# Searching PEER experts head by head for all token tiles, with three of five tiles' gates scattered into device memory

### What does this kernel compute?

```python
q = (xb @ w_q).reshape(blk, PEER_HEADS, 2, PEER_HALF)
s = jnp.einsum('thpd,phkd->thpk', q, sub_keys).astype(jnp.float32)
sv, si = lax.top_k(s, PEER_TOPK)
cand = sv[:, :, 0, :, None] + sv[:, :, 1, None, :]
cand_idx = si[:, :, 0, :, None] * N_KEYS + si[:, :, 1, None, :]
top_s, top_pos = lax.top_k(cand.reshape(blk, PEER_HEADS, PEER_TOPK * PEER_TOPK), PEER_TOPK)
idx = jnp.take_along_axis(cand_idx.reshape(...), top_pos, axis=-1)
g = jax.nn.softmax(top_s, axis=-1)
u = u_tab[idx]
v = v_tab[idx]
act = jax.nn.gelu(jnp.einsum('thkd,td->thk', u, xb).astype(jnp.float32), approximate=False)
return jnp.einsum('thk,thkd->td', (g * act).astype(xb.dtype), v)
```

### What does the change do?

Heads are now the outer loop: in eight groups of eight blocks each, one head's two halves are projected, scored and searched for all five tiles, and its 16 experts chosen, so that the choice of every tile is spread over blocks 0 to 63. Tile 2's gates are also scattered and added in device memory (NS = 3: 384 indirect DMAs a layer instead of 256, the table to be cleared grows from 256 to 384 tokens), and the one-hot path keeps only the 64 tokens of tile 3 (8 batches). GpSimd scatters 16 DMAs a tile as soon as a head is chosen, tiles in turn. The wait at block 112 stays. The diff, cut to its core:

```diff
@@ -65,18 +65,17 @@
 NQ = TD // QT
 PT = TT // QT
 BT = 8
-FIND, PLAIN, BATCHES = 16, 4, TT // BT
-PER_TILE = PLAIN + BATCHES
-NS = 2
+PER_HEAD, PLAIN, BATCHES = 8, 4, TT // BT
+NS = 3
 SQ = NS * PT
-ONES = FIND + (NS + 2) * BT
-LAST = (TD - (NP - 1) * TT) // BT
-TAIL = ONES + (NP - 1 - NS) * PER_TILE + PLAIN + LAST
+ONES = PER_HEAD * PH
+LAST = (TD - NS * TT) // BT
+TAIL = ONES + PLAIN + LAST
 READY = NK - 16
...
-SHARES = ((0, SQ // 2), (SQ // 2, SQ), (SQ, (SQ + NQ) // 2), ((SQ + NQ) // 2, NQ))
+SHARES = ((0, PT), (PT, 2 * PT), (2 * PT, SQ), (SQ, NQ))
...
-        is_b = s.sb("is_b", [TT, PH, TOPK])
-        ra = s.sb("ra", [TT, PH, TOPK])
-        rb = s.sb("rb", [TT, PH, TOPK])
-        pick = s.sb("pick", [TT, PH * TOPK, TOPK])
+        cand = s.sb("cand", [TT, NT, NCAND])
+        crest = s.sb("crest", [TT, NT, NCAND])
+        best = s.sb("best", [TT, NT, TOPK])
+        expd = s.sb("expd", [TT, NT, TOPK])
+        pos = s.sb("pos", [TT, NT, TOPK], U32)
+        part = s.sb("part", [TT, NT, TOPK], U32)
+        shift = s.sb("shift", [TT, 2, NT, TOPK], U32)
+        is_b = s.sb("is_b", [TT, NT, TOPK])
...
@@ -1701,33 +1701,23 @@
                 for n in range(2, LOAD):
                     load(n, n)
 
-                def find(i, b, slabs_left=True):
-                    n = 4 * i + b
-                    if slabs_left:
-                        wait(sp, slab_split, n + 3)
-                        sp.dma_start(slab[:, b % 2], wq[bass.ds(n + 4, 1)].rearrange("o p k m -> (o p) k m")
-                                     ).then_inc(slab_landed[b % 2], 16)
-                    load(n + LOAD, b + LOAD)
-                    store(n, b)
-
-                with sp.Fori(0, HP // 4 - 1) as i:
-                    for b in range(4):
-                        find(i, b)
-                for b in range(4):
-                    find(HP // 4 - 1, b, False)
+                for n in range(ONES):
+                    load(n + LOAD, n + LOAD)
+                    store(n, n)
+                    s_next = 2 * (n // PER_HEAD) + 3 + n % PER_HEAD
+                    if n % PER_HEAD in (1, 2) and s_next < HP:
+                        sp.wait_ge(slab_split, s_next - 1)
+                        sp.dma_start(slab[:, s_next % 2], wq[s_next]).then_inc(slab_landed[s_next % 2], 16)
...
-                for t in range(NP - 1 - NS):
-                    tile(t, BATCHES)
-                tile(NP - 1 - NS, LAST)
+                tile(0, LAST)
...
@@ -1811,9 +1799,8 @@
 
                 def scatter(t, h):
 
-                    if h == 0:
-                        pool.wait_ge(at_ready, t + 1)
-                    else:
+                    pool.wait_ge(at_ready, h + 1)
+                    if h:
                         pool.wait_ge(scattered[t], 16 * TOPK * h)
                     for n in range(TOPK * h, TOPK * h + TOPK):
                         pool.indirect_dma_start(
@@ -1823,11 +1810,9 @@
                         ).then_inc(scattered[t], 16)
 
                 pool.wait_ge(a["gates_cleared"][layer], 16 * FILLS)
-                for step in range(PH + 2):
-                    if step < PH:
-                        scatter(0, step)
-                    for h in ((), (), (0,), (1,), (2,), (3,), (4,), (5,), (6,), (7,))[step]:
-                        scatter(1, h)
+                for h in range(PH):
+                    for t in range(NS):
+                        scatter(t, h)
...
@@ -1914,41 +1899,37 @@
                 pe.wait_ge(keys_landed, 16)
                 pe.wait_ge(q_cleared, 1)
                 scores(0, 0)
-                project(2, 2)
+                hidden(1, 1, (1,))
                 scores(1, 1)
-                hidden(1, 1, (1,))
-                for b in range(2, 4):
-                    project(b + 1, b + 1)
-                    scores(b, b)
-                    hidden(b, b)
-                with pe.Fori(1, HP // 4 - 1) as i:
-                    for b in range(4):
-                        project(4 * i + b + 1, b + 1)
-                        scores(4 * i + b, b)
-                        hidden(4 * i + b, b)
...
+
+                def search(h, first=0, last=False):
+                    for b in range(first, PER_HEAD):
+                        hidden(PER_HEAD * h + b, b)
+                        if b == 0:
+                            scores(2 * h + 1, 1)
+                        if b == PER_HEAD - 2 and not last:
+                            project(2 * h + 2, 0)
+                        if b == PER_HEAD - 1 and not last:
+                            project(2 * h + 3, 1)
+                            scores(2 * h + 2, 0)
+
+                search(0, 2)
+                with pe.Fori(1, PH - 1) as h:
+                    search(h)
+                search(PH - 1, 0, True)
 
...
 
-                for t in range(NP - 1 - NS):
-                    tile(t, BATCHES)
-                tile(NP - 1 - NS, LAST)
+                tile(0, LAST)
...
@@ -2037,51 +2018,37 @@
                 copy_q(0, 0)
                 high(2, 2)
 
...
-                for n in range(FIND, ONES):
-                    high(n + LOW, n + LOW)
+                for n in range(ONES):
+                    h, b = n // PER_HEAD, n % PER_HEAD
+                    high(n + LOW, n + LOW, behind_gelu=True)
+                    if n == 1:
+                        copy_q(1, 1)
+                    if b == 0 and h:
+                        copy_q(2 * h + 1, 1)
+                    if b == PER_HEAD - 1 and h + 1 < PH:
+                        copy_q(2 * h + 2, 0)
+                    if b in (1, 2) and h + 1 < PH:
+                        slab_top(2 * h + 1 + b, 1 + b)
                     gelu(n, n)
-                    if n % 8 == 4:
-                        exponentials((n - FIND) // 8)
...
-                v.wait_ge(idx_made, made + 2)
-                v.tensor_scalar(h_idx[:], pair_of[:], token[:], None, ALU.add).then_inc(idx_ready, 1)
-                v.wait_ge(idx_ready, 1)
-                choose(NS + 1, NS, FIND + 8 * NS + 8, STEPS * (NS + 1))
+                def search(s, chain):
+
+                    sc, p = score, s % 2
+                    v.wait_ge(score_ready, s + 3)
+                    for t in range(NT):
+                        ins = v.max(values[:, p, t, 0:8], sc[:, t])
+                    chain(ins)
+                    for t in range(NT):
+                        v.max_index(topi[:, p, t, 0:8], values[:, p, t, 0:8], sc[:, t])
+                        ins = v.match_replace(rest[:, t], values[:, p, t, 0:8], sc[:, t], NEG)
+                        if t == NT - 1:
+                            ins.then_inc(score_free, 1)
+                    v.wait_ge(score_free, s + 2)
+                    for t in range(NT):
+                        ins = v.max(values[:, p, t, 8:16], rest[:, t])
+                    chain(ins)
+                    for t in range(NT):
+                        ins = v.max_index(topi[:, p, t, 8:16], values[:, p, t, 8:16], rest[:, t])
+                    chain(ins)
+                    chain(v.tensor_copy(ranks[:, p].rearrange("t n r -> t (n r)"), topi[:, p].rearrange("t n r -> t (n r)")))
...
+                def choose(h, piece, chain):
+
+                    if piece == 0:
+                        v.tensor_tensor(cand[:, :, 0:CANDA * 16].rearrange("t n (x y) -> t n x y", y=16),
+                                        bc(values[:, 0, :, 0:CANDA], 3, 16), bc(values[:, 1], 2, CANDA), ALU.add)
+                        chain(v.tensor_tensor(cand[:, :, CANDA * 16:NCAND].rearrange("t n (x y) -> t n x y", y=4),
+                                              bc(values[:, 0, :, CANDA:16], 3, 4), bc(values[:, 1, :, 0:4], 2, CANDB), ALU.add))
+                        for t in range(NT):
+                            ins = v.max(best[:, t, 0:8], cand[:, t])
+                        chain(ins)
...
+                    elif piece == 4:
+                        equal(chain, ra)
+                        weigh(chain, 0)
...
+                    elif piece == 7:
+                        v.wait_ge(exped, h + 1)
+                        chain(v.tensor_reduce(total[:], expd[:], AX.X, ALU.add))
+                        chain(v.reciprocal(total[:], total[:]))
+                        chain(v.tensor_tensor(gate[:], expd[:], bc(total[:], 2, TOPK), ALU.mult))
+                        f = slice(TOPK * h, TOPK * h + TOPK)
+                        v.tensor_copy(gate_s[:, :, f], gate[:, 0:NS])
+                        v.tensor_copy(low_i[:], found[:, 0, 0:NS])
+                        chain(v.scalar_tensor_tensor(pair_at[:], found[:, 1, 0:NS], float(SQ * GB * QT), bc(place[:], 2, TOPK),
+                                                     ALU.mult, ALU.add))
+                        v.tensor_single_scalar(low_i[:], low_i[:], GB - 1, ALU.bitwise_and)
+                        chain(v.scalar_tensor_tensor(pair_at[:], found[:, 0, 0:NS], float(NK * SQ * QT), pair_at[:],
+                                                     ALU.mult, ALU.add))
```

(232 more changed lines are left out.)

63 lines of the change are left out of this document (removed).

### What did one profiled run look like?

The page is one execution under the profiler, slowest core; times in us unless marked ns, Lnnn a source line. Parts: engine busy times, 40 slices in busy tenths (PEclk is TensorE's granted clock), DMA queues, the critical chain, the costliest instruction groups (busy, mean ns, idle before and its releaser), DMA issues. The chain is left out here.

```text
span 3937.5 us, 70283 instructions
## 1 busy us (share of the span) xinstructions
PE 3785.4 (96%) x25721; PEld 3545.3 (90%) x25721; DVE 2489.7 (63%) x4757; ACT 1098.4 (28%) x1445; POOL 1508.2 (38%) x1121
## 2 busy tenths in 40 slices
PE   8878899999999999999999989999999999999998
PEld 8764689999999998999998679999999998999997
DVE  3542357787752247878886947788763225888786
ACT  2211243233332222222213344233332222222222
POOL 0001000078888425444420000028888815444441
PEclk9878899999999999999999999999999999999999
DMA  7245433255676569988874323246577657988984
GB/s 263 75 142 222 159 108 112 97 137 130 166 171 150 157 187 253 269 260 262 262 218 166 113 73 110 95 124 137 135 177 168 138 174 214 270 261 261 257 266 128
DMA packets 346186, 695.50 MB, mean 177 GB/s; under 512 B 116993, under 2 KB 176514, under 8 KB 345666
## 3 DMA queue, kind: packets, MB, share of 16 engines
q1 hardware_dynamic: 221890, 563.33, 44.7%
q0 software_dynamic: 124160, 130.48, 16.6%
HBM read 559.66 MB, written 133.40 MB: 176 GB/s over the span
## 5 line engine op out<-in xcount | busy, mean ns | idle before, releaser
L1819 POOL DMA_INDIRECT summed_gates<-experts_over_s_gate_s,experts_over_s_at_gate x512 | 905.9, 1769 | 972.4 <-DVE experts_over_s_at_gate L2264 801.8
L1884 PE MATMUL ps<-peer_xh,experts_ul 128*128 128x260 f32 x4096 | 1163.0, 284 | 0.0
L1886 PE MATMUL ps<-peer_xh,experts_uh 128*128 128x260 f32 x4096 | 1159.6, 283 | 0.0
L1885 PE MATMUL ps<-experts_over_x_xl,experts_uh 128*128 128x260 f32 x4096 | 1158.2, 283 | 0.0
L2105 DVE TENSOR_TENSOR experts_ul<-experts_u,experts_uh 128x1024 fp32r<-128x1024 f32 x512 | 626.8, 1224 | 694.2 <-ACT experts_uh L1999 691.5
L1999 ACT ACTIVATE experts_uh<-experts_u 128x1024 fp32r<-128x1024 f32 x512 | 540.4, 1056 | 964.4 <-PE ps L1966 725.8
L1884 PEld LDWEIGHTS ps<-peer_xh,experts_ul 128*128 128x128 f32 x4096 | 774.9, 189 | 0.0
L1885 PEld LDWEIGHTS ps<-experts_over_x_xl,experts_uh 128*128 128x128 f32 x4096 | 771.1, 188 | 0.0
L1886 PEld LDWEIGHTS ps<-peer_xh,experts_uh 128*128 128x128 f32 x4096 | 771.0, 188 | 0.0
L1964 PE MATMUL ps<-experts_over_a_ah,experts_ul 128*128 128x448 f32 x2048 | 751.4, 367 | 10.2 <-DVE experts_over_a_al L2332 10.2
L1965 PE MATMUL ps<-experts_over_a_al,experts_uh 128*128 128x448 f32 x2048 | 750.0, 366 | 0.0
(11 more groups left out here) (391 smaller groups left out, 4739.1 us busy)
## 6 DMA issues: line engine op xcount, KB each, us to landing
experts_u<-peer_u SPq DMA_DIRECT2D x256, 512.0 KB
experts_u<-peer_v SPq DMA_DIRECT2D x256, 512.0 KB
hidden<-experts_act SPq DMA_DIRECT2D x256, 260.0 KB, 2.1
experts_act<-hidden SPq DMA_DIRECT2D x256, 224.0 KB, 6.1
experts_over_b_g<-summed_gates SPq DMA_DIRECT2D x64, 512.0 KB, 5.8
gates<-experts_over_b_g SPq DMA_DIRECT2D x48, 512.0 KB, 3.3
experts_over_b_g<-gates SPq DMA_DIRECT2D x64, 384.0 KB, 6.9
mla_ct<-cache POOLq DMA_DIRECT2D x64, 320.0 KB, 7.0
```

What stands on the lines that cost most here:

```text
L1819: pool.indirect_dma_start(out=summed_gates.rearrange("(n o) -> n o", o=1), out_offset=bass.IndirectOffsetOnAxis(ap=at_gate[:, t, n:n + 1], ...
L1884: pe.matmul(o, ul[:, b % 4, c], xh[:, c, h, 0:TH], start=(c == 0), stop=False)
L1885: pe.matmul(o, uh[:, b % 4, c], xl[:, c, h, 0:TH], start=False, stop=False)
L1886: mm = pe.matmul(o, uh[:, b % 4, c], xh[:, c, h, 0:TH], start=False, stop=(c == KC - 1))
```

### How fast was the old version?

| | |
|---|---|
| median of 3 runs | 3931.05 us (3930.86 to 3934.01) |
| the profiled execution: time, span | 3939.15 us, 3937.5 us |
| TensorE busy | 3785.4 us (96%) |
| VectorE busy | 2489.7 us (63%) |
| ScalarE busy | 1098.4 us (28%) |
| GpSimd busy | 1508.2 us (38%) |
| 512 scatters of gates, GpSimd | 905.9 us, 1769 ns each |

### Faster or slower?

New time over old: 1.0029, so close to no change.

Over 14 runs of each, the changed kernel took 3944.17 us (3932.48 to 3952.94) against 3931.61 us (3928.34 to 3935.13) before: a ratio of 1.0029, 95% interval 1.0020 to 1.0039. It is slower by 12.6 us: the direction was forecast, but the loss is less than a fifth of the 69 us that 4000 us would have been, and the time lies near the low end of the range (3935 to 4045 us). Its profiled execution took 3947.11 us, with a span of 3945.5 us.

The account below looks back on a forecast made before the run. TensorE was taken to bound the stage; 31 us saved against a stall near 67 us gave +36 us a layer, 72 us for both, less a little for landing waits: 4000 us, 8 times in 10 between 3935 and 4045.

Parts of the forecast that it names:

- What TensorE saves: In each layer, 16 of 24 one-hot batches at 2.0 us leave TensorE's path: 31 us, block 112 at about 1325 us.
- When the scatters start: GpSimd's first scatter moves from 798 us to about 618 us, about 70 us after a start near 548 us.
- the stall: TensorE stops near 1348 us behind SyncE's wait at block 112 and goes on at 1415 us: near 67 us.
- That SyncE's wait stops TensorE after four more blocks: SyncE holds back u's loads at block 112; TensorE runs four more blocks, resuming about 8 us after the last scatter lands.
- VectorE's search by heads would fit beside the blocks: VectorE's load of one head, some 52 us of 60, should just fit beside TensorE's blocks.
- How long the scatters take: On GpSimd, 384 scatters at some 2.05 us each take 787 us and end near 1405 us.
- the net: TensorE's saving against its stall at block 112: +36 us a layer, 72 us for both layers.
- The forecast's strongest case for a faster kernel: GpSimd scatters at 1.55 plus 0.3 us end near 1330 us, in time: 3870 us; faster by over 0.2%, chance 0.12.

### Why the direction was right and the size was not

**The main cause of the outcome.** The change makes a layer's gates wait for 384 scatters of GpSimd instead of 256, and SyncE waits for the last of them at block 112 before it loads u for the blocks behind. They ended 46 us after block 112 was stored, TensorE had four blocks in hand and stood still for 32.6 us in each layer, and worked at half clock for some us behind it (3.2 us lost). The one-hot matmuls taken off TensorE gave 29.8 us. That is +5.8 us in one layer and +5.3 us in the other; the kernel went from 3931.61 to 3944.17 us, ratio 1.0029 (1.0020 to 1.0039). With the wait moved from block 112 to block 120 alone, and every scatter kept, the kernel took 3876.0 us, 0.9843 of the kernel before (0.9805 to 0.9882): no stall, and 57 of the 60 us that the removed matmuls are worth in two layers.

**What TensorE saves: right.** 31 us a layer were expected for 16 one-hot batches at 2.0 us; counted from the stage's start, block 112 was stored 29.8 us earlier (782.5 us instead of 812.4 us, to rounding).

**When the scatters start: right.** 70 us behind the stage's start were expected, 70.5 us were measured. But the forecast took 548 us for that start and added the scatters to it, while its time for block 112 came from a trace in which the stage started at 543.5 us; this made the stall 4.5 us too long.

**That SyncE's wait stops TensorE after four more blocks: right.** TensorE stopped 22.3 us after block 112's store (23 expected), and came back 8.7 us after the last scatter's end (10 expected). That VectorE's search by heads would fit beside the blocks held too: TensorE waited 1.2 us in a layer for the scores' buffer.

**How long the scatters take: the step that failed.** 384 at 2.05 us, 787 us, were expected; they took 758.2 us, 1.975 us each. The 29 us make up most of the 34 us by which the stall was overestimated (67 us against 32.6 us), and since the net is a small difference of two large terms, +36 us a layer became +5.8. The pace was read from GpSimd's count beside a busy VectorE (24 in 50 us at 80%) and beside an idle one (27 in 50 us at 22%), as if VectorE's busy share set it. It is the kind of work that counts. With three 1.22 us comparisons (tensor_tensor of 1024 elements) added to each block from 76 on, GpSimd issued 66 scatters in 150 us; with three MAX8 of 1.23 us in their place, and VectorE busy for the same 125 us, it issued 79, as many as without them. The kernels took 4022.65 and 3949.23 us.

How it comes about can be read in the traces scatter by scatter. Rows of VectorE and GpSimd in the first layer, other engines left out (start us, us), first the kernel before, then the changed one:

```profile
881.42 2.29 DVE L2164 TENSOR_TENSOR experts_pick<-experts_pick,experts_over_x_ranks 128x2048 f32<-128x2048 f32 x1
881.96 3.16 POOL L1819 DMA_INDIRECT summed_gates<-experts_over_s_gate_s,experts_over_s_at_gate  x1 [0.30 <-issue]
883.74 2.29 DVE L2214 TENSOR_REDUCE experts_ijg<-experts_pick 128x128 f32<-128x2048 f32 x1
885.43 1.54 POOL L1819 DMA_INDIRECT summed_gates<-experts_over_s_gate_s,experts_over_s_at_gate  x1 [0.30 <-issue]
```

```profile
716.99 1.49 DVE L2129 TENSOR_REDUCE experts_found<-experts_pick 128x80 f32<-128x1280 f32 x1
717.27 1.54 POOL L1806 DMA_INDIRECT summed_gates<-experts_over_s_gate_s,experts_over_s_at_gate  x1 [0.30 <-issue]
718.51 1.23 DVE L2072 TENSOR_TENSOR experts_ul<-experts_u,experts_uh 128x1024 fp32r<-128x1024 f32 x1
719.12 2.04 POOL L1806 DMA_INDIRECT summed_gates<-experts_over_s_gate_s,experts_over_s_at_gate  x1 [0.30 <-issue]
```

A scatter that started while a tensor_tensor was running ended 1.41 us after that operation did: the tensor_tensor of the first rows ended at 883.71 us and the scatter (881.96 and 3.16) at 885.12 us; in the second rows the ends are at 719.74 and 721.16 us. A scatter that started inside a tensor_reduce took the 1.54 us that it takes beside an idle VectorE, even with 1.2 us of the reduce still to run. So a scatter takes 1.54 us, or what is left of the tensor_tensor in flight at its start plus 1.41 us if that is more. This gives the duration of 254 of the first layer's 256 scatters before, and of 383 of 384 after, to within 0.05 us. A tensor_tensor that starts later in a scatter does not lengthen it. Beside no VectorE work at all a scatter took 1.54 us (44 scatters before, 96 after), and beside search operations alone (MAX8, FIND_INDEX8, MATCH_REPLACE8) 1.54 us again (16 and 50 of them).

So each tensor_tensor can hold up only the one scatter that starts inside it, and the loss goes by VectorE's tensor_tensor work and not by the number of scatters. The change keeps the wide work of the choice (1280 elements a head for five tiles against 2048 a tile for eight heads) and drops 48 one-hot operations of 1.22 us a layer, so that the tensor_tensor work beside the scatters stayed near 200 us (207 before, 195 after) while the scatters grew by half. Before, 116 of 256 scatters were held up, after, 106 of 384 (those over 1.6 us), for 58 us in sum before and 50 us after: 384 times 1.845 us (1.54 and the 0.305 between two) plus 50 us is the 758 us measured. Besides, GpSimd waited 8.2 us for its own landings in the layer before, and not at all with three tiles in turn.

The page "SBUF — State Buffer" of the Trainium skill, section "Who interferes with whom", states that a VectorE instruction with two inputs in SBUF contends with a GpSimd instruction that reads SBUF, and that one with a single such input outside the two-port modes does not. The pair of runs agrees with both sentences: 66 scatters in 150 us beside comparisons of two tiles in SBUF, 79 beside MAX8 of one. The same page's section "Summary: rules for kernel authors" states that the second of two such instructions to issue is blocked until the first has finished. The traces agree where the tensor_tensor came first (the scatter ended 1.41 us behind its end). They do not show it the other way round: VectorE's 1024-element tensor_tensors that started during a scatter took 1.22 to 1.23 us, as long as the others.

**What was left out.** That TensorE comes back from a long stall at half clock was not in the sum: 3.2 us a layer. The forecast's strongest case for a faster kernel had the scatters at their shortest pace, 1.85 us each. They would then have ended 779 us behind the stage's start, just in time for the wait at 782.5 us (an estimate: 70.5 plus 384 times 1.845); the 50 us in which they were held up by tensor_tensors kept them from that.

**What stays open.** Comparisons and MAX8 differ in what they read (two tiles or one) and in what they write (1024 elements or 8 a partition), and no run separates the two; nor is it known what a scatter does in its last 1.41 us. The spread of the times, 20.5 us for the changed kernel, was not followed up either; the kernel before spread over 7 us beside it and over 21 us (3928.27 to 3949.03) beside the experiments, so it need not be the change's.

### What carries over to other kernels?

Before work is moved to an engine with room to spare, find the wait at which its last piece is due and put both ends on one time axis: here 30 us of TensorE's work were bought with a chain of 384 GpSimd issues that ended 46 us behind its wait, and moving that wait by eight blocks turned a loss of 0.3% into a gain of 1.6%. Price an engine's issues by what they take alone plus what the other engine's interfering operations hold them up, sorted by kind of operation, and not by a pace read beside a busy share; here that was a nearly fixed sum (58 and 50 us a layer), though the issues grew from 256 to 384. Where the answer is a small difference of two large terms, 4% in one of them decides it, and the range should say so.

### What did the runs show of the hardware?

A scatter with addition issued by GpSimd (one element from each of 128 partitions) took 1.54 us with 0.305 us to the next. If a tensor_tensor of VectorE was running when it started, it ended 1.41 us behind that operation: it took up to 3.16 us beside one of 2048 elements (2.29 us), and 2.00 us in the mean in a stretch of 150 us filled with 1.22 us comparisons. MAX8 of the same length left it at 1.54 us, and so did a tensor_reduce with up to 1.2 us still to run (7 scatters in the first layer before, 7 after). VectorE's comparisons kept their 1223 ns meanwhile, so that only GpSimd paid. After 33 us without matmuls TensorE's granted clock was 0.50 (1.2 GHz) for the first 5 us of work, 0.89 in the next 5, and full from then on, which cost about 3 us.
